# Two-layer hybrid decoder step on one core: reordered gated projections, feed-forward end, final norm and kernel entry

## The diff under test

Nothing that is computed changes. Embedding weights are split as a quarter slab into a place `wp` of their own, and no longer take part in the `wh`/`wl` turns; PE runs gate tile n+1 ahead of embedding tile n. All 8 tiles are written out on every engine. Before the last feed-forward pair, six units start on the first hidden tile while the second is being split. In the feed-forward's end, `xh` and `xl` of group 0 start earlier and `xl` of group 1 lies between the last adds. The K/V product leaves its last two k tiles to the end. The final norm sums squares tile by tile beside the projection and writes `y` in six parts. At the entry the loads alternate, and the sums lie between the first units. The core of the diff:

```diff
+def gate_slabs():
+    order = [("gate", 0)]
+    for n in range(1, KT):
+        order += [("gate", n), ("p", n - 1)]
+    return order + [("p", KT - 1)]
...
-            first += [(g, k) for g in range(G - 1) for k in range(KT - late, KT)]
+            first += [(g, k) for k in range(KT - late, KT) for g in range(G - 1)]
```

SP: loads at the entry, stores at the end:

```diff
+            load_x(0)
             load_slab(0)
+            load_x(1)
             load_slab(1)
+            load_x(2)
...
+            for g in range(G):
+                sp.wait_ge(y_done, 2 * g + 1)
+                sp.dma_start(y_tiles[:, 0:KT - 2, cols(g)], h[:, 0:KT - 2, cols(g)]).then_inc(y_out, 16)
+                sp.wait_ge(y_done, 2 * g + 2)
+                sp.dma_start(y_tiles[:, KT - 2:KT, cols(g)], h[:, KT - 2:KT, cols(g)]).then_inc(y_out, 16)
```

POOL:

```diff
+            def split_gates(unit):
+                for i, (kind, m) in enumerate(gate_slabs()):
+                    if kind == "gate":
+                        split(i % 2, m % 2)
+                        continue
+                    if m:
+                        pool.wait_ge(unit_done, unit + (2 * m + 1) * G)
+                    parts(i % 2, wp[:, 0, :], wp[:, 1, :], PK * P)
```

ACT, entry:

```diff
                 for k in range(KT):
                     cast_x(G_MIX0, g, k)
-                square(g)
-            inverse_rms()
+                if g:
+                    inverse_rms_of(g - 1)
+                square(g, first_sq)
+            inverse_rms_of(G - 1)
```

ACT, start of the gated projection:

```diff
+                act.wait_ge(unit_free, first)
+                for k in range(KT // 2):
+                    cast_x(gi, 0, k)
                 for g in range(G):
                     act.wait_ge(unit_free, ready[g])
                     if g == G - 1:
                         act.wait_ge(p_in, 16 * ples.up())
                         nc.scalar.activation(ah[:, :, :], praw, ACT.Copy).then_inc(a_hi, 1)
-                    for k in range(KT):
+                    for k in range(0 if g else KT // 2, KT):
                         cast_x(gi, g, k)
```

ACT, last projection (`square_tile` squares one tile of `h` and then multiplies it with the final gain):

```diff
+                for n in range(2, KT):
+                    square_tile(n - 2)
+                    gate_sigmoids(n)
+                    units.up(G)
```

DVE, entry:

```diff
+            for k in range(KT):
+                rest_of_x(G_MIX0, 0, k)
+            sum_of_squares(0, first_sq, first_ssq)
+            for k in range(KT):
+                rest_of_x(G_MIX0, 1, k)
+            projected(F, 0)
+            for k in range(KT):
+                rest_of_x(G_MIX0, 2, k)
+            for g in range(1, G):
+                sum_of_squares(g, first_sq, first_ssq)
+                projected(F, g)
```

DVE, end of the feed-forward part:

```diff
-                tail_adds(next_gi, True, p_rest)
+                for n in range(half):
+                    add_unit(half + n, 0)
+                    rest_of_x(next_gi, 0, n)
+                for n in range(half):
+                    rest_of_x(next_gi, 0, half + n)
+                    add_unit(half + n, 1)
+                for n in range(half):
+                    rest_of_x(next_gi, 1, 2 * n)
+                    add_unit(half + n, 2)
+                    rest_of_x(next_gi, 1, 2 * n + 1)
+                p_rest()
+                for k in range(KT):
+                    rest_of_x(next_gi, 2, k)
```

DVE, gated projection of the first layer:

```diff
+                first_gates()
+                for n in range(2, KT - 1):
+                    for g in range(G):
+                        gate_evac(n, g)
+                    for g in range(G):
+                        gated(n - 1, g)
+                for g in range(G):
+                    gate_evac(KT - 1, g)
+                    if g < G - 1:
+                        for k in range(KT - 2):
+                            rest_of_x(next_gi, g, k)
+                for n in (KT - 2, KT - 1):
+                    for g in range(G):
+                        gated(n, g)
+                    for g in range(G - 1):
+                        rest_of_x(next_gi, g, n)
+                for k in range(KT):
+                    rest_of_x(next_gi, G - 1, k)
+                sums_of_squares()
```

DVE, end:

```diff
-            for k in range(KT):
-                nc.vector.scalar_tensor_tensor(h[:, k, :], h[:, k, :], gain[:, G_FIN, k:k + 1], rstd[:, :],
-                                               ALU.mult, ALU.mult).then_inc(y_done, 1)
+                for g in range(G):
+                    dve.wait_ge(rstd_done, rst.up())
+                    row = rstd[:, cols(g)].rearrange("p (o t) -> p o t", o=1).broadcast_to([P, KT - 2, GW])
+                    nc.vector.tensor_tensor(h[:, 0:KT - 2, cols(g)], h[:, 0:KT - 2, cols(g)], row, ALU.mult)\
+                        .then_inc(y_done, 1)
+                    for k in (KT - 2, KT - 1):
+                        last = nc.vector.scalar_tensor_tensor(h[:, k, cols(g)], h[:, k, cols(g)],
+                                                              gain[:, G_FIN, k:k + 1], rstd[:, cols(g)], ALU.mult,
+                                                              ALU.mult)
+                    last.then_inc(y_done, 1)
```

PE (`SUM_AFTER` is (0, 3, 4)):

```diff
+            def first_units(slot):
+                held = []
+                for n in range(2):
+                    for g in range(G):
+                        unit_start(True)
+                        held.append((n, g, banks.next()))
+                        exact(held[-1][2][:, 0:GW], slot, 2 * n, ah[:, 0, cols(g)], al[:, 0, cols(g)], True, False)
+                pe.wait_ge(a_ready, ars.up(G))
+                for n, g, b in held:
+                    exact(b[:, 0:GW], slot, 2 * n + 1, ah[:, 1, cols(g)], al[:, 1, cols(g)], False, True)\
+                        .then_inc(unit_done, 1)
...
             for i in range(12):
                 x_unit(i % G, whole if i < G else None)
-                if i == G - 1:
-                    xs.up(G * KT)
-                    for g in range(G):
-                        square_sum(g)
+                if i in SUM_AFTER:
+                    square_sum(SUM_AFTER.index(i), first_ssq)
```

More of the change, by code:

```diff
@@ L839, in ffn, with gate_sigmoids, ple_start @@
                 last = KT // 2
-                units.up(last * G)
-                return [units.up(last) for g in range(G)]
+                return units.up(last * G), [units.up(last) for g in range(G)]
             firsts = Count()
-            def ple(gi, layer, ready, next_gi):
+            def gate_sigmoids(n):
+                for g in range(G):
+                    act.wait_ge(unit_free, units.up())
+                    nc.scalar.activation(gate_rows[n % 2][:, cols(g)], gate_rows[n % 2][:, cols(g)], ACT.Sigmoid)\
+                        .then_inc(gate_act, 1)
+            def ple_start(gi, layer, first, ready):
                 act.dma_start(praw, pT[bass.ds(layer, 1), :, :, :].rearrange("o p k t -> (o p) k t")).then_inc(p_in, 16)
+                act.wait_ge(unit_free, first)
+                for k in range(KT // 2):
+                    cast_x(gi, 0, k)
                 for g in range(G):
@@ L860, in ple @@
                     nc.scalar.activation(gate_s[:, cols(g)], gate_s[:, cols(g)], ACT.Sigmoid).then_inc(gate_act, 1)
-                units.up(2 * G)
-                rounds = KT - 2
-                with act.Fori(0, rounds) as i, looped(i, rounds, un=(units, 6)):
-                    gate_groups(ACT.Sigmoid)
+                units.up(G)
+                gate_sigmoids(1)
+                units.up(G)
+            def ple(gi, layer, first, ready, next_gi):
+                ple_start(gi, layer, first, ready)
+                for n in range(2, KT - 1):
+                    gate_sigmoids(n)
                     units.up(G)
@@ L1338, in ple @@
+                for n in (KT - 2, KT - 1):
                     for g in range(G):
                         gated(n, g)
-                dve.wait_ge(unit_free, units.at())
-                for g in range(G):
-                    dve.wait_ge(unit_done, units.up())
-                    nc.vector.tensor_tensor(gate_s[:, cols(g)], banks.next()[:, 0:GW], rstd[:, cols(g)], ALU.mult)\
-                        .then_inc(unit_free, 1)
-                    if g < G - 1 and next_gi is not None:
-                        for k in range(KT - 1):
-                            rest_of_x(next_gi, g, k)
+                    for g in range(G - 1):
+                        rest_of_x(next_gi, g, n)
@@ new lines, in ple, with add_square, last_ple @@
+                for k in range(KT):
+                    rest_of_x(next_gi, G - 1, k)
+                sums_of_squares()
+            def add_square(k):
+                dve.wait_ge(tile_sq, k + 1)
+                wait(dve, sq_added, k - 1)
+                nc.vector.tensor_tensor(ssq_row, ssq_row, stage[:, k % 2, :], ALU.add).then_inc(sq_added, 1)
+            def last_ple():
+                first_gates()
+                for n in range(2, KT):
+                    dve.wait_ge(unit_free, units.at())
+                    for g in range(G):
+                        gate_evac(n, g)
+                        if g == 0 and n > 2:
+                            add_square(n - 2)
+                    for g in range(G):
```

(13 more changed lines are left out.)

290 lines of the change are left out of this document (175 added, 115 removed).

## The program it belongs to

```
h = h + mix
h = h + swiglu(rmsnorm(h, g_ffn[layer]), w_ffn_in[layer], w_ffn_out[layer])
gate = sigmoid(rmsnorm(h, g_ple[layer]) @ w_ple_gate[layer])
h = h + (p[layer] @ w_ple_in[layer]) * gate
...
y = rmsnorm(h, g_final)
```

## Baseline

| what | value |
|---|---|
| median of 3 runs | 3394.4 us (3391.87 to 3396.82) |
| the profiled execution | 3397.02 us, its span 3395.3 us |
| PE, PEld busy | 93%, 88% |
| DVE, ACT, POOL busy | 52%, 22%, 29% |
| mean granted TensorE clock | 0.965 |

### One profiled run, no edit

One profiled execution on the slowest core, in us unless ns is written; L12 is line 12 of the kernel. 1 busy time (PEld: TensorE's weight loads), 2 busy tenths in 40 slices (PEclk: granted clock), 3 DMA queues, 4 the chain that ended last, 5 costly groups with the idle time before them and its releaser, 6 DMA issues. The chain is left out here.

```text
span 3395.3 us, 59948 instructions
## 1 busy us (share of the span) xinstructions
PE 3167.7 (93%) x24506; PEld 2993.3 (88%) x24506; DVE 1777.7 (52%) x2568; ACT 741.5 (22%) x1267; POOL 999.6 (29%) x642
## 2 busy tenths in 40 slices
PE   6999999979999999998899978888999999999985
PEld 6889888869999999998899946557999999999985
DVE  4665556575434444446712178896254444444565
ACT  3111111122000000012301067775120000000221
POOL 5122122213223232323332322332223323232242
PEclk9999999979999999999999989999999999999997
DMA  3111111101111111111122455564111111111112
GB/s 102 46 45 45 39 45 46 39 27 44 50 43 45 48 43 49 43 57 56 56 103 92 176 186 206 191 225 172 50 44 44 50 43 44 49 43 49 57 50 76
DMA packets 72526, 247.52 MB, mean 73 GB/s; under 512 B 11058, under 2 KB 15154, under 8 KB 71986
## 3 DMA queue, kind: packets, MB, share of 16 engines
q1 hardware_dynamic: 64594, 221.15, 20.0%
q10 hardware_dynamic: 7776, 24.11, 1.9%
HBM read 218.88 MB, written 26.35 MB: 72 GB/s over the span
## 5 line engine op out<-in xcount | busy, mean ns | idle before, releaser
L1488 PE MATMUL psum<-xh,wh 128*128 128x352 f32 x4032 | 1328.4, 329 | 57.3 <-POOL wl L602 44.6
L1492 PE MATMUL psum<-xl,wh 128*128 128x352 f32 x4032 | 1304.3, 323 | 0.0
L1493 PE MATMUL psum<-xh,wl 128*128 128x352 f32 x4032 | 1303.5, 323 | 0.0
L600 POOL CAST wh<-raw 128x1024 fp32r<-128x1024 f32 x236 | 258.7, 1096 | 2029.5 <-PE psum L1488 1067.0
L1488 PEld LDWEIGHTS psum<-xh,wh 128*128 128x128 f32 x4032 | 766.2, 190 | 79.4 <-issue 55.7
L1492 PEld LDWEIGHTS psum<-xl,wh 128*128 128x128 f32 x4032 | 768.1, 191 | 2.1
L1493 PEld LDWEIGHTS psum<-xh,wl 128*128 128x128 f32 x4032 | 765.3, 190 | 0.0
L602 POOL TENSOR_TENSOR wl<-raw,wh 128x1024 fp32r<-128x1024 f32 x236 | 591.1, 2504 | 18.9
L1036 DVE TENSOR_TENSOR h<-h,psum 128x352 f32<-128x352 f32 x672 | 346.5, 520 | 344.1 <-PE psum L1493 344.0
L1488 PE MATMUL psum<-ah,wh 128*128 128x352 f32 x1344 | 447.4, 333 | 50.1 <-DVE h L1036 21.3
L1492 PE MATMUL psum<-al,wh 128*128 128x352 f32 x1344 | 441.9, 329 | 0.0
(11 more groups left out here) (181 smaller groups left out, 2796.6 us busy)
## 6 DMA issues: line engine op xcount, KB each, us to landing
raw<-in_wstream SPq DMA_DIRECT2D x236, 512.0 KB, 3.5
h<-in_kT_cache SPq DMA_DIRECT2D x64, 512.0 KB, 4.9
h<-in_v_cache SPq DMA_DIRECT2D x64, 512.0 KB, 5.4
h<-in_xT SPq DMA_DIRECT2D x3, 1408.0 KB, 11.0
out_kT_out<-work ACTq DMA_DIRECT2D x8, 528.0 KB, 2.7
out_vT_out<-work ACTq DMA_DIRECT2D x8, 528.0 KB, 2.7
qT_scratch<-work ACTq DMA_DIRECT2D x8, 528.0 KB, 2.9
h_scratch<-h SPq DMA_DIRECT2D x1, 4224.0 KB, 14.4
```

Of the source, the lines that this page charges most:

```text
L600: nc.gpsimd.tensor_copy(wh[:, slot, :], raw[:, slot, :]).then_inc(split_hi, 1)
L1488: ins = mm(out, wh[:, slot, ws], mh, start=first, stop=False)
L1492: mm(out, wh[:, slot, ws], ml, start=False, stop=False)
L1493: return mm(out, wl[:, slot, ws], mh, start=False, stop=last)
```

## Measured

Change in run time: -1.5%.

| | before | after |
|---|---|---|
| median, first series | 3393.14 us (3382.26 to 3396.82, 4 runs) | 3338.84 us (3336.06 to 3348.83, 4 runs) |
| median, second series | 3389.76 us (3382.53 to 3401.53, 7 runs) | 3343.6 us (3339.37 to 3345.79, 4 runs) |
| ratio, 95% interval | | 0.9846 (0.9823 to 0.987); 0.9862 (0.9834 to 0.9891) |
| profiled execution, span | 3397.02, 3395.3 us | 3336.06, 3334.3 us |
| mean granted TensorE clock | 0.965 | 0.975 |

The change makes the kernel faster by 1.5%, some 50 us. The forecast was 3333.4, within 3308 to 3354; the two medians lie 5.4 and 10.2 us above it. Between the two profiled executions lie 61.0 us, the very number of the forecast's sum, and that is a coincidence: three terms of the sum are smaller than forecast, and a stage that nobody edited ran 9.7 us shorter.

What follows compares the result with a forecast made beforehand. PE was taken to set the time. Gains 2 x 4.3 + 5.4 + 8.9 + 7.5 + 6.8 + 0.3 - 1.9 + 20.8 + 4.6 = 61.0 us took 3397.0 to 3336, less 2.6 for the median: 3333.4, range 3308 to 3354.

Steps and rivals of the forecast that it cites:

- The feed-forward's last pair: 18 matmuls on hidden tile 0 come first and cover PE's 2.48 us idle and 1.7 us slow clock: 4.3 us per layer.
- The gate start: Start of the gated projection, gate 0 to gate 2: gate 2 starts at E+34.6, gaining 5.4 and 8.9 us.
- E: Time mark: end of the last feed-forward pair's 24 units, which is the first matmul of gate 0.
- rival 1: Holding between POOL and DVE is milder in the new order, gate 0 waits little: 15 us, 3318; chance 0.22.
- The middle tiles: POOL's waits between gate and embedding products go: 1.35 us per tile, 7.5 and 6.8 us in the two layers.
- Rival 2: Middle tiles: the wait per tile moves instead of going, the 14.3 us stay, time 3348; chance 0.08.
- rival 4: Written-out tiles make PE fetch 12 x 90 matmuls; at 0.08 us each it costs 86 us, 3419; chance 0.02.
- `wp` at tile 7: Single `wp` is split only after embedding tile 6, without cover: PE waits 1.9 us once per layer.
- `xl` of tile 7: First layer to K/V: this write comes 15.5 us after gate 7; gain 0.3 us, the 1.9 us `wp` wait included.
- The end: From last useful matmul to span's end: only tile 7's squares left, end at +17.8 us, gain 20.8 us.
- Rival 3: Entry and end pay less: entry 0, end 14, 11 us less, 3345; chance 0.12.
- The entry: Kernel start: PE starts at 12.9 us, 9.3 us earlier, but later waits leave a gain of 4.6 us.

Runs made afterwards that it cites:

- Experiment 1: Changed kernel, but in the last feed-forward pair PE releases POOL's split with the first matmul on hidden tile 1, not tile 0: 3336.84 us, ratio 0.983.
- experiment 2: Changed kernel, with the embedding rows' rounded part cast between second and third square and their rest made after the three sums: 3335.04 us, ratio 0.9819.
- experiment 4: Changed kernel with the whole old entry (3352.92 us, ratio 0.9865), or with only the new load order kept there (3341.64 us, 0.9847).
- Experiment 5: Changed kernel, but POOL splits each quarter slab of embedding weights four times over into the same place: one run, 3350.87 us.
- run 90: Not a label of a run: the words say that the written-out tiles execute 90 matmuls in 14.35 us, 0.159 each.
- the late sums: Changed kernel with three edits (POOL release, embedding rest, two `wp` places), plus gate-start sums of squares one group later on PE: 3317.5 us, ratio 0.9764.

## Afterwards

### Why the prediction was right or wrong

The call (faster, 0.96) held, and both medians came inside the range, 5.4 and 10.2 us above the forecast. One place of the mechanism failed; elsewhere only sizes were off, most by under 1 us. The working, step by step:

- **The feed-forward's last pair, "Gain 4.3 us in each layer": this step failed.** Its cover was right (18 matmuls with free banks), but it did not ask what the earlier first matmul releases. It released POOL's split on top of DVE's `al`, whose three writes took 3.56 instead of 1.39 us, and the wait of 2.48 us came back as one of 2.45. The term measured 0.05 and -0.1 us. The rows for it stood in the earlier trace rows, and the prediction used them for the next step. Experiment 1 has the 4.3 us with the release held.
- **The gate start** was laid out right. The last add ended at E + 8.4 (forecast 8.5), group 2's `xl` let PE go on at E + 13.4 as forecast, and gate 2 came at E + 35.05 against 34.6. So the hold counted from the earlier trace rows was the right size, and rival 1, a milder one, is out. Experiments 1, 2 and 4 have it singly: 2.17, 2.06 and 2.11 us lost by DVE. The Trainium skill, page "SBUF — State Buffer", section "SBUF: two separate sides", states it as an exclusive lock between GpSimd and VectorE operations with two SBUF inputs, for a whole instruction; the trace agrees, with these three delays of about one POOL subtraction less the overlap.
- **The middle tiles** gained 1.47 us each (15.82 to 14.35) where 1.35 was forecast, and the waits on POOL are gone. One tile of the kernel before, cut at the first matmul of each gate:

```profile
1585.14:1600.96 15.82, 14.73 (x90) 14.45 (x91) 8.76 (x10) 1.50 (x3) 7.02 (x4) 1.00 0.20 66
```


Experiment 5 shows the cover as large as claimed. Rival 2 is out, and rival 4 too: the written-out tiles run 90 matmuls in 14.35 us, 0.159 each.
- **`wp` at tile 7** made PE wait 1.83 and 1.45 us, forecast 1.9. In layer 0 `xl` of tile 7 let PE go on 15.0 us after gate 7, forecast 15.5. From E on, layer 0 gained 13.8 us in all (forecast 13.2) and layer 1 14.0 (13.8).
- **The end** took 18.7 us from the last useful matmul, forecast 17.8. `rstd` of group 0 and the multiplications came when forecast (third group done at +13.1, forecast 12.7), the last store was issued at +13.1 and the span ended 5.6 us later, where 6.0 were forecast from +11.8 on. Short rows did not make the stores slow. Rival 3 had 11 us less than forecast for entry and end together; it was 2.9 less.
- **The entry, 4.6 us**: unit 5 started at 45.17, forecast 44.8, with waits of 1.36, 1.80 and 1.80 us in the three places where 2.5, 1.7 and 1.9 were forecast. But from 46.3 to 49.5 its matmuls were 0.29 us apart, the 1.2 GHz level, which was not counted and costs some 1.6 us. Measured 2.7 us in this pair of profiles and 3.8 as a mean.
- **Not in the sum**: the unedited stage's scatter, +9.7 us, which by luck made up for the 8.6 us of the pair and part of what entry and end fell short in the profiled execution. Without it and the 1.2 and -0.3 us of the other unedited stages, the changes gave 50.4 us; the medians say 54.3 and 46.2.

### What to carry to other kernels

Before starting an engine's work earlier, list what its first instruction releases, and look at what the released engine does to the one whose result is awaited next: here a start some 2.5 us earlier was worth nothing, and the same start with the release held back was worth 4.3 us per layer. Each wait removed on a busy path shows the next one, so lay out the whole stretch and move the consumers together, as the late sums did (35.05 to 30.72 us). Where whole runs scatter by 10 us and more, read an edit from the length of its own stretch in two or more profiles, and never explain a total before the unedited stages have been compared.

### What the runs showed of the hardware that was not expected

- The hold between POOL and DVE doesn't depend on the size of DVE's operation: 8 elements per partition took 2.28 us beside a POOL subtraction of 2.34, and 0.17 us otherwise.
- POOL can be held as well: beside DVE's sum its subtraction of a slab took 3.62 us (experiment 2, from 1535.44) where 2.37 to 2.56 are usual.
- A wait of 2.45 us in the last pair doesn't always cost the clock. Of the fourteen pairs with this wait in the seven profiles that have it, twelve took 27.0 to 27.3 us and two 25.64; the kernel before, with its 2.48 us, has one of 25.7 (layer 0 of its second profile). So about 1.6 of the forecast's 4.3 us are there in most executions of the pair, not in all. In experiment 2 the same pair, with the same wait, ran at either level afterwards, in layer 0 and in layer 1:

```profile
1494.45:1520.09 25.64, 23.19 (x147) 22.90 (x146) 20.63 (x34) 5.35 (x11) 7.40 (x4) 1.00 0.19 69
3168.46:3195.70 27.24, 24.79 (x146) 24.50 (x146) 20.82 (x34) 5.35 (x11) 7.40 (x4) 0.94 0.18 65
```
